# Pooling and convolution in one stage, two expert units in dead mixer columns, 512-column gate/up matmuls

### Which function is being tuned?

```python
def ec_moe(x, w_router, w_gate, w_up, w_down):          # 16 experts, 32 tokens each; twice
    ...
    xin = x[bidx, idx]
    h = jax.nn.silu(jnp.einsum('becd,edf->becf', xin, w_gate)) * jnp.einsum('becd,edf->becf', xin, w_up)
    out = jnp.einsum('becf,efd->becd', h, w_down) * gates[..., None].astype(x.dtype)
    ...
def swiglu(h, w_gate, w_up, w_down):                    # D_FF = 2816; four times
    return (jax.nn.silu(h @ w_gate) * (h @ w_up)) @ w_down

def third_block(...):                                   # layer 0
        proj = h @ ab_w_in[i]
        u_pool, u_val, u_gate = jnp.split(proj, ab_cuts, axis=-1)
        y_pool = pool_mixer(u_pool, pool_w[i], pool_scale[i])      # trailing means over 2, 4, 8, 16 tokens, minus the token, 128x128 map
        y_conv = conv_module(u_val, u_gate, conv_w[i], conv_b[i], conv_ln_g[i], conv_ln_b[i])   # GLU, 31 causal taps, LayerNorm, silu
        y = jnp.concatenate([y_pool, y_conv], axis=-1) @ ab_w_out[i]
```

### What was edited?

1. `pool_conv` becomes one stage, joined to the one before. The input units come in the order gate, value, pooled. The convolution of all four channel groups is done on TensorE: GpSimd makes a table of taps, 32 shifted copies within the on-chip memory lay four neighbouring tokens of 32 channels on 128 partitions, and 128 matmuls with 32 stationary columns each sum eight groups of four taps. The output product's chunks are placed between the steps.
2. Units 6 and 7 of each expert stream get a place of their own in arena columns that the mixer no longer uses, and are loaded after the ring's units. The order in which pairs of slots are handed out now counts the rounded parts that live in them. The expert stage gathers its first tokens in two halves, and the other tokens after unit 7.
3. Gate and up: one matmul of the high weight tile streams 512 columns (high and low part of x) into a bank of its own, and one of the low tile streams 256. ScalarE copies one half of the bank, VectorE adds the other, then scales.

```diff
     def add_pair(self, stream, u):
 
-        slot = 2 * min(range(SLOTS // 2), key=lambda i: (max(self.free_at[2 * i:2 * i + 2]), i))
+        def free(i):
+            homes = [self.high_free[q] for k in (2 * i, 2 * i + 1) if k >= RING for q in (2 * (k - RING), 2 * (k - RING) + 1)]
+            return max(self.free_at[2 * i:2 * i + 2] + homes)
+
+        slot = 2 * min(range(SLOTS // 2), key=lambda i: (free(i), i))
...
+    def extra(self, k):
+        return self.arena[:, EXTRA_AT + 2 * SLOT * k:EXTRA_AT + 2 * SLOT * (k + 1)]
...
+    def load_extra(self, sp, u):
+        (place, src), = self.parts[u]
+        sp.dma_start(place(self.slot(u)), src).then_inc(self.m.extra_loaded[self.slots[u]], 16)
...
             joined.sync(sp, s, lambda eng: eng.wait_ge(s["sums_ready"], 2 * H))
+            experts.load_extra(sp, EXTRA[0])
+            sp.wait_ge(s["gated"], H)
+            experts.load_extra(sp, EXTRA[1])
...
                         if j == 0:
+                            pe.wait_ge(s["xin_vector"], HALF // 2)
+                            pe.wait_ge(s["xin_scalar"], HALF // 2)
+                        if j == 2:
+                            gather_second()
+                        if j == 4:
                             pe.wait_ge(s["xin_vector"], HALF)
-                        if j == 4:
                             pe.wait_ge(s["xin_scalar"], HALF)
+                        if j == 8:
                             gather_rest(0)
-                        if j == 8:
+                        if j == 10:
                             gather_rest(1)
...
             joined.sync(sp, s, lambda eng: eng.wait_ge(s["out_ready"], H))
+            sp.wait_ge(s["gated"], H)
+            for u in EXTRA:
+                experts.load_extra(sp, u)
...
                         for f in range(2):
-                            last = three(pe, acc[:, f * T:(f + 1) * T], [x[:, f * P:(f + 1) * P] for x in w], [m.xT_r[:, c, k, :] for k in range(2)],
-                                         f == 0 and c == 0, c == DC - 1, skip_group_check=True)
+                            high, low = (x[:, f * P:(f + 1) * P] for x in w)
+                            acc = m.ps[:, bank(u, part, f), :]
+                            pe.matmul(acc, high, m.xT_r[:, c, :, :].rearrange("p k t -> p (k t)"), start=(c == 0), stop=False, skip_group_check=True)
+                            last = pe.matmul(acc[:, 0:T], low, m.xT_r[:, c, 0, :], start=False, stop=(c == DC - 1), skip_group_check=True)
...
+                act.copy(two(gate, u), sides(u, 0)[0]).then_inc(s["gate_copied"], 1)
                 act.wait_ge(s["scaled"], u + 1)
                 act.activation(gate[:, u % 2, :], gate[:, u % 2, :], ACT.Silu).then_inc(s["silu_out"], 1)
                 if u > 0:
                     rounded(u - 1)
+                m.highs(act, gs.piece(4 * u + 4 + LEAD) - 1)
+                gs.wait_used(act, 2 * u + 1)
+                if u >= 2:
+                    act.wait_ge(s["hidden_low"], u - 1)
+                act.copy(two(prod, u), sides(u, 1)[0]).then_inc(s["up_copied"], 1)
...
-                gs.wait_used(dve, 2 * u)
-                dve.tensor_tensor(gate[:, u % 2, :].rearrange("p (j t) -> p j t", j=2), m.ps[:, u % 2 * 2, :].rearrange("p (j t) -> p j t", j=2),
-                                  bview(late.rows_of, 1, 2), ALU.mult).then_inc(s["scaled"], 1)
+                dve.wait_ge(s["gate_copied"], u + 1)
+                dve.tensor_tensor(two(gate, u), sides(u, 0)[1], two(gate, u), ALU.add).then_inc(s["gate_summed"], 1)
+                dve.wait_ge(s["gate_summed"], u + 1)
+                dve.tensor_tensor(two(gate, u), two(gate, u), bview(late.rows_of, 1, 2), ALU.mult).then_inc(s["scaled"], 1)
                 m.lows(dve, gs.piece(4 * u + 4 + LEAD) - 1)
-                gs.wait_used(dve, 2 * u + 1)
+                dve.wait_ge(s["up_copied"], u + 1)
+                dve.tensor_tensor(two(prod, u), sides(u, 1)[1], two(prod, u), ALU.add).then_inc(s["up_summed"], 1)
                 dve.wait_ge(s["silu_out"], u + 1)
...
+                dve.tensor_tensor(prod[:, u % 2, :], gate[:, u % 2, :], prod[:, u % 2, :], ALU.mult).then_inc(s["hidden"], 1)
...
     late = m.late
-    proj = Projection(m, in_stream, ("scaled", "scaled", "scaled"), [uT[:, C * u:C * u + C, :] for u in range(3)], late.rows_of)
-    with m.stage("pool_conv_in", *proj.names, "spread", "spread_moved", joined=True) as (block, s):
...
+        def shifted(engine, half, blocks, landed):
+            groups = slice(2 * half, 2 * half + 2)
+            for b in blocks:
+                for k in range(S):
+                    engine.dma_start(z4[32 * k:32 * k + 32, groups, b, :], zp[32 * b:32 * b + 32, groups, k:k + SHIFTED]).then_inc(landed, 16)
...
+            pool.wait_ge(s["cw_moved"], S)
+            pool.tensor_tensor(taps.rearrange("p c b j n -> p (c b j) n"), bview(m.const("stack"), 1, C * B * J),
+                               bview(cw.rearrange("p i j -> p (i j)"), 2, 32), ALU.mult).then_inc(s["taps_made"], 1)
+            for half in range(2):
+                pool.wait_ge(s["gated"], half + 1)
+                shifted(pool, half, (2, 3), s["first_shifted_too"] if half == 0 else s["last_shifted_too"])
...
+            def convolve(half):
+
+                pe.wait_ge(s["first_shifted"] if half == 0 else s["last_shifted"], 16 * 2 * S)
+                pe.wait_ge(s["first_shifted_too"] if half == 0 else s["last_shifted_too"], 16 * 2 * S)
+                for c in (2 * half, 2 * half + 1):
+                    for j in range(J):
+                        for b in range(B):
+                            last = pe.matmul(conv(c)[32 * b:32 * b + 32, :], taps[:, c, b, j, :], z4[:, c, b, S * j:S * j + T],
+                                             start=(j == 0 and c % 2 == 0), stop=(j == J - 1), tile_position=(0, 32 * b), skip_group_check=True)
+                last.then_inc(s["conv_done"], 1)
...
+            pe.wait_ge(s["taps_made"], 1)
+            convolve(0)
+            pe.wait_ge(s["means_ready"], 1)
+            pe.wait_ge(s["pool_w_loaded"], 16)
+            for g in range(C):
+                last = pe.matmul(second(g), pw[:, g, :], dm[:, g, :], start=True, stop=True)
+            last.then_inc(s["pooled"], 1)
+            convolve(1)
+            chunk(0)
+            pe.wait_ge(s["biased"], C)
+            for t in range(TT):
+                for c in range(C):
+                    last = pe.transpose(m.ps[:, 4 + t, c * P:(c + 1) * P], acc[:, c, t * P:(t + 1) * P], ident)
+            last.then_inc(s["acc_turned"], 1)
+            chunk(1)
+            chunk(2)
+            pe.wait_ge(s["normed"], 1)
+            pe.wait_ge(s["pool_low"], C)
+            for c in range(C):
+                for t in range(TT):
+                    last = pe.transpose(second(c)[:, t * P:(t + 1) * P], tn[:, t, c * P:(c + 1) * P], ident)
+            last.then_inc(s["back_turned"], 1)
+            chunk(3)
+            chunk(4)
+            chunk(5)
+            pe.wait_ge(s["conv_low"], C - 1)
+            out.finish(pe, own["answered"], lambda: pe.wait_ge(s["conv_low"], C))
+            tail.tensor(pe, own)
...
-            ColumnStream(m, a["ab_w_in_3"][0], [[(c, BANK)] for c in (0, 512, 1024)])
+            ColumnStream(m, a["ab_w_in_3"][0], [[(c, BANK)] for c in (1024, 512, 0)])
```

More of the change, by code:

```diff
@@ L162, in __init__ @@
         self.queue = []
+        self.extra_loaded = [ctx.enter_context(nc.semaphore(f"extra{k}_loaded")) for k in range(len(EXTRA))]
+        self.extras = 0
         self.bias_stored = ctx.enter_context(nc.semaphore("bias_stored"))
@@ L392, with __init__ @@
 class Stream:
-    def __init__(self, m, units, sizes=(), pairs=0):
-        self.pairs = pairs
+    def __init__(self, m, units, sizes=(), pairs=0, extra=()):
+        self.pairs, self.extra = pairs, extra
         self.m, self.parts, self.n, self.begin = m, units, len(units), m.use_count
@@ L400, in __init__ @@
         for u, parts in enumerate(units):
-            slot, full, end, pieces = m.add_pair(self, u) if u < pairs else m.add_unit(self, u, parts, sizes[u] if sizes else ())
+            if u in extra:
+                slot, full, end, pieces = m.add_extra()
+            elif u < pairs:
+                slot, full, end, pieces = m.add_pair(self, u)
+            else:
+                slot, full, end, pieces = m.add_unit(self, u, parts, sizes[u] if sizes else ())
             self.slots.append(slot)
@@ L502, in expert_stream @@
     ends = [[(lambda slot, k=k: slot[:, k * D:(k + 1) * D], rows[c, e + k]) for k in range(2)] for c in range(DC // 2, DC) for e in range(0, EQ, 2)]
-    return Stream(m, units + ends, (), len(units))
+    return Stream(m, units + ends, (), len(units), EXTRA)
 def ffn_stream(m, wg, wu):
@@ L1644, in _ @@
                     stream.fill(sp, 3 * DC * q + j + 1 - SLOTS // 2)
+                    if under and (q, j) == (0, EXTRA[-1] + SLOTS // 2):
+                        under.begin(sp, s, stream.end[EXTRA[-1]])
```

(101 more changed lines are left out.)

264 lines of the change are left out of this document (123 added, 141 removed).

### Where does the old version spend its time?

How to read it: one execution, slowest core, us unless ns; L and a number is a source line. 1 busy time by engine, 2 the same in 40 slices (tenths; PEclk the granted TensorE clock), 3 DMA queues, 4 the chain that set the end, 5 groups by cost and what they waited for, 6 DMA issues and landing times. The chain is left out here.

```text
span 2841.8 us, 34779 instructions
## 1 busy us (share of the span) xinstructions
PE 2529.0 (89%) x14801; PEld 1814.9 (64%) x14801; DVE 1217.6 (43%) x1881; ACT 934.1 (33%) x1490; POOL 59.1 (2%) x60
## 2 busy tenths in 40 slices
PE   9898787877998889879978989999789999998998
PEld 7642222236732233228767877998789899887997
DVE  6620000026612000016666564655655565566654
ACT  5420000016510000014454434544554454434543
POOL 0010000001010000001000000000000000001000
PEclk9999999998999999999999999999989999989999
DMA  7099999993299999999223435555245555544452
GB/s 270 24 429 427 424 427 428 428 391 130 90 421 425 426 426 426 428 357 259 76 76 125 155 127 170 164 185 186 79 134 179 192 178 182 167 150 147 149 184 76
DMA packets 229162, 690.43 MB, mean 243 GB/s; under 512 B 35953, under 2 KB 135233, under 8 KB 205328
## 3 DMA queue, kind: packets, MB, share of 16 engines
q1 hardware_dynamic: 227728, 685.06, 64.3%
q0 software_dynamic: 1280, 3.15, 0.4%
HBM read 687.09 MB, written 5.28 MB: 244 GB/s over the span
## 5 line engine op out<-in xcount | busy, mean ns | idle before, releaser
L520 PE MATMUL accumulators<-xT_halves,weight_highs 128*128 128x256 f32 (+1 forms) x4400 | 816.7, 288 | 14.5 <-DVE weight_lows L267 4.9
L267 DVE TENSOR_TENSOR weight_lows<-weight_ring,weight_highs 128x1024 fp32r<-128x1024 f32 (+1 forms) x504 | 610.8, 1229 | 434.1 <-ACT weight_highs L258 429.6
L520 PEld LDWEIGHTS accumulators<-xT_halves,weight_highs 128*128 128x128 f32 (+1 forms) x4400 | 696.5, 195 | 24.3 <-issue 14.0
L258 ACT CAST weight_highs<-weight_ring 128x1024 fp32r<-128x1024 f32 (+1 forms) x504 | 517.3, 1042 | 437.5 <-PE accumulators L520 426.4
L520 PE MATMUL accumulators<-xT_halves,weight_lows 128*128 128x256 f32 (+1 forms) x2200 | 629.5, 286 | 0.0
L1777 PE MATMUL accumulators<-weight_ring,arena 128*32 128x512 f32 x2048 | 467.7, 617 | 97.7 <-DMA weight_ring<-in_moe_w_up 50.9
L520 PEld LDWEIGHTS accumulators<-xT_halves,weight_lows 128*128 128x128 f32 (+1 forms) x2200 | 427.8, 194 | 0.5
L1777 PEld LDWEIGHTS accumulators<-weight_ring,arena 128*32 128x32 f32 x2048 | 134.5, 113 | 423.0 <-issue 422.7
L520 PE MATMUL accumulators<-weight_highs,arena_halves 128*128 128x512 f32 x1040 | 333.3, 398 | 12.5 <-PEq L361 5.4
L1777 PE MATMUL accumulators<-weight_ring,work 128*32 128x512 f32 x896 | 207.3, 617 | 34.6 <-DMA weight_ring<-in_moe_w_down 24.1
L520 PEld LDWEIGHTS accumulators<-weight_highs,arena_halves 128*128 128x128 f32 x1040 | 199.6, 192 | 57.6 <-issue 11.9
(11 more groups left out here) (438 smaller groups left out, 1988.2 us busy)
## 6 DMA issues: line engine op xcount, KB each, us to landing
weight_ring<-in_moe_w_gate SPq DMA_DIRECT2D x64, 2048.0 KB, 18.7
weight_ring<-in_moe_w_up SPq DMA_DIRECT2D x64, 2048.0 KB, 19.0
weight_ring<-in_moe_w_down SPq DMA_DIRECT2D x56, 2048.0 KB, 18.9
weight_ring<-in_ffn_w_gate SPq DMA_DIRECT2D x44, 1024.0 KB, 5.3
weight_ring<-in_ffn_w_up SPq DMA_DIRECT2D x44, 1024.0 KB, 5.3
weight_ring<-in_ffn_w_down SPq DMA_DIRECT2D x44, 1024.0 KB, 4.8
weight_ring<-in_l_w_in SPq DMA_DIRECT2D x38, 1024.0 KB, 5.1
weight_ring<-in_moe_w_down SPq DMA_DIRECT2D x32, 512.0 KB, 14.0
```

The source lines that it names most:

```text
L258: act.copy(p.high(), p.raw()).then_inc(self.high_ready, 1)
L267: dve.tensor_tensor(p.low(), p.raw(), p.high().bitcast(F32), ALU.subtract).then_inc(self.low_ready, 1)
L520: last = pe.matmul(out, left[a], right[b], start=(start and i == 0), stop=(stop and i == 2), **kw)
```

### How long did it take before?

| | before |
|---|---|
| median of the runs | 2847.45 us (2847.34 to 2849.79) |
| profiled execution | 2843.57 us, span 2841.8 us |
| TensorE, VectorE, ScalarE busy | 2529.0, 1217.6, 934.1 us |
| VectorE, the 60 convolution taps (L3509) | 23.83 us |
| 70 to 140 us: DMA share | 0.06 |
| 140 to 200 us and 200 to 620 us: DMA share | 1.00 and 1.00 |
| 200 to 620 us: TensorE busy | 332.77 us, 1452 records |
| 690 to 760 us: DMA share | 0.15 |
| 760 to 900 us: DMA share | 0.94 |
| 1800 to 1920 us (gate and up): TensorE, VectorE, ScalarE busy | 120.00, 70.75, 54.83 us |

### What happened to the run time?

Faster: a run takes 2.3% less time than it did.

The changed kernel took 2780.5 us (2780.2 to 2785.8) against 2847.4 us: ratio 0.977 (95% interval 0.976 to 0.979), 67 us less. On another chip it was 2781.6 against 2843.0 us: ratio 0.979 (0.977 to 0.980).

The account below looks back on a forecast made before the run. Three stretches, each bound differently: TensorE's waits in pooling and convolution (minus 25 us), DMA in the expert stages (minus 19), matmul count in gate and up (minus 19). Sum minus 63, so 2784 us, range 2764 to 2812.

Parts of the forecast that it names:

- three terms of it: Pooling and convolution minus 25 us, expert loads minus 19, gate and up minus 19; together minus 63.
- Pooling and convolution: From input product's end to output product's first residual: 77 us, TensorE mostly waiting, becomes 52 us, minus 25.
- The stretch behind the input product: VectorE's time from input product's end to output product's first residual, 77 us before, put at 52 us after.
- Expert loads: Both expert stages: two more units on board and loads started in idle DMA time save 9.6 us each, minus 19.
- the price per unit: Expert stages: DMA takes 4.8 us a unit, so two units more on board save 9.6 us a stage.
- Gate and up: Four networks: one 512-column matmul replacing two of 256 saves 0.013 us, 1408 times, minus 19 us.
- The price per matmul: Gate and up: 0.120 us for 256 columns, 0.227 for 512, so 0.013 us saved per replaced pair.
- The feared stall of the longer chain: Gate and up: delayed weight rounding stalls TensorE 3 us on 44 unit pairs, plus 132 us, 2935 us; slower given 0.04.

### Why was the prediction right?

The forecast was 2784 us, 63 below the kernel before; measured were 2780.5 us, 67 below. The sum came out because three terms of it were wrong by 5 to 9 us in directions that cancel, which is luck. **The main cause is the pooling and convolution stage, 34.2 of the 63.4 us between the two spans (118.9 to 84.7 us), and the main cause of that is the convolution on four column tiles at once:** with the same matmuls issued tile after tile the stage takes 113.8 us, which gives 29 of the 34 us back. Against the kernel before, TensorE's convolution fell from 28.8 us for two channel groups to 14.2 us for all four, and its waits behind the input product from 22.5 us to 1. Of these waits 14.0 us lay behind the two stage entries that are gone; the entries were not put back alone, so that no run shows what they are worth by themselves.

*Pooling and convolution, forecast minus 25, measured minus 34.* The forecast took the taps off VectorE, dropped the stage entries and let the output product fill the waits, and all three happened. It had two things wrong ahead of that. It said that TensorE mostly waited for the taps on VectorE before; the waits for VectorE were 4.1 us (1.9 and 2.3), and TensorE was in flight for 28.8 us with its own half of the taps, beside VectorE's. And the sizes were off, in opposite directions.
- The stretch behind the input product was put at 52 us. That sum holds about 14 us of convolution (the lower end of an estimate of 14 to 27), 2 of pooling, 5 of turns (transposes), 22 of output product and 8 of stalls. It took 36.5. The convolution took 14.2 us (256 records of 0.056 us). What was too large were the stalls (1.0 us), the turns (2.1 us) and the output product (19 us up to the first residual). The lower end can be read from the expert stage of the kernel before, in a run of records with no wait inside:

```profile
322.66 7.06 PE L1777 MATMUL accumulators<-weight_ring,arena 128*32 128x512 f32 x32 [2.73 <-DMA weight_ring<-in_moe_w_up]
```

That is 0.221 us for a record of 512 columns with two tiles by turns; half the columns on twice the tiles would be 0.055. Tile after tile a record of the convolution costs 0.172 us, 3.1 times as much. The Trainium skill's "TensorEngine Tiling (Array Packing)" gives, under Theoretical Speedup, up to four times for operands of 32 columns; the traces agree in direction, with 3.1.
- The sum left out what moves into the input product. TensorE now spreads the tap weights there (3.75 us, after 0.86 us of waiting for a copy on GpSimd), and comes back with the granted clock at 0.57, mostly the lower of its two levels (1.2 GHz). Two windows of TensorE after, clock third from the end:

```profile
1972.00:1976.00 4.00, 3.56 (x32) 3.56 (x32) 2.79 (x3) 0.21 (x1) 0.91 (x8) 1.00 0.88 266
1976.00:1980.00 4.00, 4.00 (x22) 3.96 (x22) 0.00 (x0) 1.03 (x4) 2.59 (x1) 0.57 0.00 0
```

Three matmuls take 0.64 us there instead of 0.36. The input product is 6.3 us longer (41.9 to 48.2 us). The clock had its price before, too: the granted clock was 0.58 in the window in which TensorE waited for the norm and the second stage entry, and 0.87 in the output product behind it.

```profile
2056.00:2069.00 13.00, 3.06 (x16) 2.43 (x16) 8.30 (x18) 5.48 (x10) 0.00 (x0) 0.58 0.00 0
2069.00:2092.00 23.00, 22.71 (x88) 18.59 (x89) 9.63 (x9) 9.26 (x10) 0.00 (x0) 0.87 0.37 117
```

After, it is 1.00 from the convolution to the end of the stage. Of the 34 us, filling the waits with the output product is worth 7 (with its first three chunks moved behind the norm the stage takes 91.7 us).

*Expert loads, forecast minus 19, measured minus 13.* The forecast held that two units more on board take 9.6 us off each stage, 4.8 us a unit; that holds only as long as the DMA is never idle. It was the limit before because six loads of 4.8 us ended just when the first slots came free. With early loads and two extra places, the eight units are there sooner, and then the DMA has nowhere to write: TensorE works on the two extra units without freeing a slot, and the sync queue's longest wait for one is 26.1 us. The DMA share falls to 0.83, 0.93 and 0.95 in the three windows from 160 to 240 us. That is 6.8 us of idle time, more than the 4 us by which the first stage falls short (5.6 won of 9.6). The step that failed is the price per unit. The two parts need each other, as the forecast took for granted. With both, the two stages' sum is 11 to 15 us below the kernel before. Without the extra places it is only 3 us below, and with the old slot order 1.6 us above, because the DMA is then at 1.01 when the first slot comes free and the extras merely queue.

*Gate and up, forecast minus 19, measured minus 14.* The price per matmul was right. The forecast saved 0.0133 us for each of 1408 pairs of 256-column matmuls that became one, 4.7 us a network; networks 1 and 4 won 4.6, networks 2 and 3 2.5. But a network of the changed kernel has two lengths, some 2 us apart, in different executions. In the two kernels that change only the order of the tiles or the place of the output product, whose networks are the changed kernel's, each of the four won 4.6 to 4.7 us, 18.5 and 18.6 us together. So the 5 us that are missing are the longer length of two networks, whose cause is open, and not the price of a matmul. Cut back into matmuls of 256 columns, the networks take what they took before to 0.1 us, so the saving is the fixed cost of a matmul with its weight load and nothing else. A step of a gate and an up unit went from 11.52 to 11.09 us with 32 matmuls fewer, 13 ns each; in the longer length it took 11.31 us, which leaves 7 ns. The Trainium skill's "TensorE: Matmul & The Clock Gate" puts that cost, under Back-to-back issue gap, at about 2.5 ns in isolation; the 13 ns measured here, with a weight load for every matmul, are more, and they decide. The feared stall of the longer chain did not come: TensorE was busy for all 110 us from 1780 to 1890 us.

*The rest.* Selected attention, which the change doesn't touch, was 1.7 us shorter; when the changed kernel ran again it was 172.6 us, as before (172.8). That is variation of single executions, not a gain.

### What carries over to other kernels?

Order the loops over small matmuls on column tiles so that the tile index is innermost and neighbours in the instruction stream sit on different tiles; here that made a record 3.1 times cheaper. Before adding prefetch room to a DMA-bound stage, look at what blocks the queue ahead of it and at which unit gives its slot back first; here room that gave back no ring slot ended in 6.8 us of idle DMA. Before calling an engine's time a wait, add up the idle times in its rows. Forecast a multi-part change part by part, and check each part against its own stage, since a right total can hide three wrong terms.

### What did the runs show of the hardware that was not expected?

The same stage of the same code has two lengths, 2 to 3 us apart, in different executions: network 2 of the changed kernel took 187.0 us in one trace and 184.9 in the next, network 1 190.0 and then 192.2, and the pooling stage 84.7 and 86.3. The retention layer, which the change doesn't touch, took 247.8 us in six traces and 245.1 in three. The granted clock in the networks is 1.00 in both. Matmuls in network 1 and in network 2 of one trace (columns: line, engine, operation, names, shapes, count, busy us, mean ns, idle before):

```profile
L3422 PE MATMUL accumulators<-xT_halves,weight_highs 128*128 128x512 f32 x331 | 114.9, 394 | 0.0
L3423 PE MATMUL accumulators<-xT_halves,weight_lows 128*128 128x256 f32 x332 | 92.0, 277 | 0.0
```

```profile
L3422 PE MATMUL accumulators<-xT_halves,weight_highs 128*128 128x512 f32 x284 | 100.4, 399 | 0.0
L3423 PE MATMUL accumulators<-xT_halves,weight_lows 128*128 128x256 f32 x284 | 79.8, 281 | 0.0
```

Each is 4 to 5 ns longer in the slower one. Where gate and up ran as 256-column matmuls, no second length was seen: each of the four networks agrees to 0.1 us in the two traces. The cause of the two lengths stays open; it wasn't tried.

While GpSimd multiplied the table of taps (7.3 us), the first of two subtractions of VectorE took 3.85 us instead of 1.23. The Trainium skill's "GPSIMD Engine Reference" says under Specifications that GpSimd shares its on-chip memory interfaces with VectorE instructions that have two such inputs, and this one has; the trace agrees. By the trace no engine waited for it.

```profile
1977.41 7.27 POOL L3573 TENSOR_TENSOR arena<-constants,small 128x4096 f32<-128x4096 f32 x1 [4.50 <-ACT small L3654]
1981.91 4.99 DVE L284 TENSOR_TENSOR weight_lows<-weight_ring,weight_highs 128x1024 fp32r<-128x1024 f32 x2 [6.85 <-ACT weight_highs L275]
```
